# Gathering the pairs' rows by features in fp32, and a second early load of two weight rows

### What is the reference?

```python
def moe(x, router_w, router_b, w1, b1, w2, b2):          # x: 288 tokens x 1024, 32 experts, top 4
    logits = xt @ router_w + router_b
    vals, idx = lax.top_k(logits, TOP_K)
    combine = jnp.sum(one_hot(idx, N_EXPERTS) * softmax(vals)[..., None], axis=1)
    for e in range(N_EXPERTS):
        gu = xt @ w1[e] + b1[e]                          # 1024 -> 2 * 1024
        gate = jnp.minimum(gu[:, :D_FF], 7.0)
        lin = jnp.clip(gu[:, D_FF:], -7.0, 7.0)
        out = (gate * sigmoid(1.702 * gate) * (lin + 1.0)) @ w2[e] + b2[e]
        acc = acc + combine[:, e:e + 1] * out
# before it: RMSNorm, one input projection, conv and pool mixers, output projection, RMSNorm
# after it: residual add and the final RMSNorm; all data fp32
```

### Which lines change?

Before, a gather ran `place` as the stationary operand against high and low fp32r parts of the normed rows (ten matmuls of 512 columns), a copy went to SBUF, and eight transposes turned the result. Now the rows themselves are stationary in fp32 and `place` is moving, so that the result comes out by features: per pair sixteen matmuls of 128 rows and eight of 32 rows, 128 columns each. The high and low parts are no longer made. The space given up (16 KB of each partition) takes `late`, two of four w1 rows per partition (2 MiB) of a unit of pair 13, loaded in the front behind `held`; the loop over pairs runs one time less and the seventh double period is written out. The final gain's load moves from the front to behind the last weights.

```diff
-        x_acc = sb("x_acc", [P, NTILE, D])
-        x_norm = sb("x_norm", [P, NTILE, D])
-        work = sb("work", [P, 8, D])
+        rows_all = sb("rows_all", [P, 15, D])
+        x_norm = rows_all[:, 0:2]
+        x_acc = rows_all[:, 2:5]
+        late = rows_all[:, 5:9].rearrange("p (j a) n -> p j (a n)", j=2)
+        gain = rows_all[:, 6]
+        work = rows_all[:, 7:15]
-        gain = sb("gain", [P, D])
...
+            def load_late():
+                rows = exp_w1[0][PAIRS * 2 - 6, 0:4 * P, :]
+                nc.sync.dma_start(late, rows.rearrange("(p j) n -> p j n", j=4)[:, 0:2]).then_inc(late_landed, 16)
...
-                with nc.sync.Fori(1, HALF - 1) as m:
+                with nc.sync.Fori(1, HALF - 2) as m:
                     h = reg(nc.sync, r * HALF + m, ROUNDS * HALF)
                     load_period(h, 0, m * 2)
                     load_period(h, 1, m * 2 + 1)
+                h6 = reg(nc.sync, r * HALF + HALF - 2, ROUNDS * HALF)
+                load_period(h6, 0, PAIRS - 4)
+                load_period(h6, 1, PAIRS - 3, kept=True)
...
             load_held()
             sp.wait_ge(z_conv_made, 1)
-            nc.sync.dma_start(gain[:], final_norm_g[None, :].to_broadcast([P, D])).then_inc(g_final_landed, 16)
+            load_late()
...
             load_last(reg(nc.sync, more * HALF + HALF, ROUNDS * HALF))
+            nc.sync.dma_start(gain_final, final_norm_g[None, :].to_broadcast([P, D])).then_inc(g_final_landed, 16)
...
-            def gather_half(c):
-                own = slice(c * BANK, (c + 1) * BANK)
-                for t in range(2):
-                    mm(psum[:, 6 + c, :], place[:, t], x_high[:, t, own], start=(t == 0), stop=False)
-                for t in range(2):
-                    mm(psum[:, 6 + c, :], place[:, t], x_low[:, t, own], start=False, stop=False)
-                return mm(psum[:, 6 + c, :], place[0:2 * NS, 2], x_low[0:2 * NS, 2, own], start=False, stop=True)
             def gather(h, b):
                 pe.wait_ge(place_ready, 2 * h + b + 1)
...
                 for c in gather_order(h, b):
                     if c == 0:
                         pe.wait_ge(back_read, 2 * h + b)
-                    gather_half(c).then_inc(g_ready, 1)
-            def turn_gathered(h, b):
-                for c in range(2):
-                    pe.wait_ge(g_read, 4 * h + 2 * b)
                     for k in range(4):
                         at_col = (4 * c + k) * P
-                        last = nc.tensor.transpose(psum[:, 6 + c, k * P:(k + 1) * P],
-                                                   gathered_rows[:, at_col:at_col + P], ident[:])
-                    last.then_inc(gt_ready, 1)
+                        for t in range(2):
+                            mm(psum[:, 6 + c, k * P:(k + 1) * P], x_norm[:, t, at_col:at_col + P], place[:, t].bitcast(F32),
+                               start=(t == 0 and k == 0), stop=False, skip_group_check=True)
+                    for k in range(4):
+                        at_col = (4 * c + k) * P
+                        last = mm(psum[:, 6 + c, k * P:(k + 1) * P], samples_norm[:, at_col:at_col + P],
+                                  place[NS:2 * NS, 2].bitcast(F32), start=False, stop=True, skip_group_check=True)
+                    last.then_inc(g_ready, 1)
...
-                        weights = held if kept and j < 2 else ring_w1[:, slot]
+                        weights = own if kept and j < 2 else ring_w1[:, slot]
...
                     second_product(h, b, 8 if b else 2, 0)
-                    turn_gathered(h + b, 1 - b)
                     second_product(h, b, 9 if b else 3, 1)
...
+                period(h6, 1, kept=(late, late_landed, 4))
...
-                    A(gathered_rows[:, c * BANK:(c + 1) * BANK], psum[:, 6 + c, :], ACT.Copy).then_inc(g_read, 1)
-            def copy_gathered_t(h, b):
-                for c in range(2):
-                    act.wait_ge(gt_ready, 4 * h + 2 * b + c - 1)
                     for k in range(4):
                         gain_gathered(4 * c + k, psum[:, 6 + c, k * P:(k + 1) * P]).then_inc(gt_read, 1)
```

More of the change, by code:

```diff
@@ L96, in hybrid_moe_layer @@
         held = sb("held", [P, 2, 2 * F])
-        x_acc = sb("x_acc", [P, NTILE, D])
-        x_norm = sb("x_norm", [P, NTILE, D])
-        x_norm_at = nc.sbuf_base - 4 * NTILE * D
-        work = sb("work", [P, 8, D])
-        work_at = nc.sbuf_base - 4 * 8 * D
+        rows_all = sb("rows_all", [P, 15, D])
+        rows_at = nc.sbuf_base - 4 * 15 * D
+        x_norm = rows_all[:, 0:2]
[3 more added lines that the diff above has]
+        work = rows_all[:, 7:15]
+        work_at = rows_at + 4 * 7 * D
         bias_rows = sb("bias_rows", [P, 3, BANK])
         bias_at = nc.sbuf_base - 4 * 3 * BANK
-        gain = sb("gain", [P, D])
         back = sb("back", [P, 2, T], F32R)
@@ L164, in hybrid_moe_layer @@
         assert at <= back_half and KC * CL >= D
-        flat_work = work[:].rearrange("p a n -> p (a n)")
+        flat_rows = rows_all[:].rearrange("p a n -> p (a n)")
+        flat_work = flat_rows[:, 7 * D:15 * D]
+        gain_final = held[:, 0, 0:D]
         flat_h = flat_work[:, 0:3 * D]
@@ L168, in hybrid_moe_layer @@
         logit_parts = flat_r[:, 0:T]
[L169 to L174, removed]
+        x_raw = flat_rows[:, 0:KD * T].rearrange("p (k n) -> p k n", k=KD)
+        first_at = KD * T
+        x_first = flat_rows[:, first_at:first_at + NTILE * D].rearrange("p (t n) -> p t n", t=NTILE)
+        pooled_at = first_at + KC * T
+        c_gate = flat_rows[:, first_at:pooled_at].rearrange("p (k n) -> p k n", k=KC)
+        p_t = flat_rows[:, pooled_at:pooled_at + NG * PL].rearrange("p (k n) -> p k n", k=NG)
+        assert first_at + NTILE * D <= 6 * D and pooled_at + NG * PL <= 6 * D
         rms_b = gain[:, 0:T]
@@ L181, in hybrid_moe_layer @@
         x1_t = w2_flat[:, x1_at:x1_at + KD * T].rearrange("p (k n) -> p k n", k=KD)
-        x1_sq = flat_h[:, 0:KD * T].rearrange("p (k n) -> p k n", k=KD)
+        x1_sq = flat_work[:, 2 * D:2 * D + KD * T].rearrange("p (k n) -> p k n", k=KD)
         assert x1_at + KD * T <= back_half
@@ L205, in hybrid_moe_layer @@
                      for i, own in enumerate((2 * 2 * KC * T - KC * T, 2 * 2 * KC * T - KC * T + BANK, 6 * D + 1536))]
[L207 to L211, removed]
+        gate_act = work[:, 2, :].rearrange("p (b n) -> p b n", b=2)
+        sig = work[:, 3, :].rearrange("p (b n) -> p b n", b=2)
+        samples_first = work[0:NS, 5, :]
+        samples_norm = x_acc[NS:2 * NS, 2, :]
+        samples_out = work[0:NS, 2, :]
+        SQUARE_ROWS = (0, 1, 3)
         gathered_t = work[:, 4, :].rearrange("p (k e n) -> p k e n", k=KD, e=2)
-        gathered_rows = work[:, 7, :]
         h_t = work[:, 5, :].rearrange("p (k e n) -> p k e n", k=KD, e=2)
@@ L217, in hybrid_moe_layer @@
         y_low = nc.alloc_sbuf_tensor_at("y_low", [P, YN, BANK], F32R, offset=work_at + 4 * 7 * D)
-        z_conv = flat_h[:, 0:KC * T].rearrange("p (k n) -> p k n", k=KC)
-        z_conv_parts = nc.alloc_sbuf_tensor_at("z_conv_parts", [P, KC, 2 * T], F32R, offset=work_at + 4 * KC * T)
+        z_conv = flat_work[:, 2 * D:2 * D + KC * T].rearrange("p (k n) -> p k n", k=KC)
+        z_conv_parts = nc.alloc_sbuf_tensor_at("z_conv_parts", [P, KC, 2 * T], F32R, offset=rows_at + 4 * first_at)
+        assert first_at + KC * 2 * T <= 5 * D
         HIGH, LOW = slice(0, T), slice(T, 2 * T)
@@ L235, in hybrid_moe_layer @@
         assert last_s + NG * NS <= 6 * D + 1024
-        squared = (w2_flat[:, conv_at:conv_at + D], gain[:], w2_flat[:, conv_at:conv_at + D])
+        squared = (w2_flat[:, conv_at:conv_at + D], gain, w2_flat[:, conv_at:conv_at + D])
         LOW_ON_DVE = (0,)
@@ L281, in hybrid_moe_layer @@
         held_landed = sem("held_landed")
+        late_landed = sem("late_landed")
         bias_landed = sem("bias_landed")
@@ L334, in hybrid_moe_layer @@
         x_norm_ready = sem("x_norm_ready")
[L335 to L339, removed]
+        samples_moved = sem("samples_moved")
         most_read = sem("most_read")
@@ L355, in hybrid_moe_layer @@
         g_ready = sem("g_ready")
-        g_read = sem("g_read")
-        gt_ready = sem("gt_ready")
         gt_read = sem("gt_read")
@@ L384, in gather_order, with normed @@
             return (0, 1) if isinstance(h, int) and h + b == 1 else (1, 0)
-        def high_of(t):
-            return x_high_samples[0:NS] if t == 2 else x_high[:, t, :]
+        def normed(t):
+            return samples_first if t == 2 else x_norm[:, t, :]
         def high_buffer(c):
@@ L437, in _ @@
         def _(sp):
-            nc.sync.dma_start(x_acc[:, 0, :], x_prompt[0][0:P, :]).then_inc(x_landed[0], 16)
+            nc.sync.dma_start(x_first[:, 0, :], x_prompt[0][0:P, :]).then_inc(x_landed[0], 16)
             for j, col in enumerate(IN_COLUMNS):
@@ L619, in _ @@
             sp.wait_ge(final_act, 3)
```

(133 more changed lines are left out.)

### What did one profiled run look like?

One profiled execution on the slowest core, in us unless ns is written; L12 is line 12 of the kernel. 1 busy time (PEld: TensorE's weight loads), 2 busy tenths in 40 slices (PEclk: granted clock), 3 DMA queues, 4 the chain that ended last, 5 costly groups with the idle time before them and its releaser, 6 DMA issues.

```text
span 1024.8 us, 11399 instructions
## 1 busy us (share of the span) xinstructions
PE 962.6 (94%) x4627; PEld 414.8 (40%) x4627; DVE 307.9 (30%) x529; ACT 179.6 (18%) x375; POOL 73.5 (7%) x63
## 2 busy tenths in 40 slices
PE   8999999999999998989898998989899898999996
PEld 8999433333343333323232333323233333333332
DVE  5898422131313222221213122131312222131212
ACT  5355411202020201001020100102020100101012
POOL 5985000000000000000000000000000000000000
PEclk9999999999999999999999999999999999999998
DMA  9878999999999999999999999999999999999995
GB/s 321 314 318 340 363 409 423 439 403 440 423 435 425 435 435 427 435 422 437 425 435 426 434 432 427 434 426 434 428 432 436 426 435 423 434 424 433 422 417 182
DMA packets 31805, 420.36 MB, mean 410 GB/s; under 512 B 4203, under 2 KB 4747, under 8 KB 13462
## 3 DMA queue, kind: packets, MB, share of 16 engines
q1 hardware_dynamic: 31275, 418.70, 97.1%
q10 hardware_dynamic: 498, 1.24, 0.3%
HBM read 418.62 MB, written 1.49 MB: 410 GB/s over the span
## 4 chain that ended last, share of the span: by engine, by line
PE 51%; DMA 45%; SPq 1%; issue 1%; ACT 0%; ACTq 0%; DVE 0%; POOL 0%; POOLq 0%; DVEq 0%
DMA ring<-in_exp_w 42%; PE psum L925 23%; PE psum L943 11%; DMA out<-work 2%; PE psum L721 2%; PE psum L723 2%; PE psum L722 2%; PE psum L818 1%; PE psum L995 1%; PE psum L755 1%; PE psum L754 1%; PE psum L753 1%; SPq L493 1%; PE psum L820 1%; PE psum L821 1%; PE psum L866 1%
## 5 line engine op out<-in xcount | busy, mean ns | idle before, releaser
L925 PE MATMUL psum<-ring,work 128*64 128x512 f32 x2032 | 465.2, 607 | 39.3 <-DMA ring<-in_exp_w 38.4
L925 PEld LDWEIGHTS psum<-ring,work 128*64 128x64 f32 x2032 | 140.1, 139 | 318.2 <-issue 260.4
L943 PE MATMUL psum<-ring,work 128*64 128x512 f32 x896 | 198.4, 595 | 7.2 <-DMA ring<-in_exp_w 7.2
L943 PEld LDWEIGHTS psum<-ring,work 128*64 128x64 f32 x896 | 64.4, 137 | 124.4 <-issue 124.4
L1326 ACT ACTIVATE work<-work 128x512 f32<-128x512 f32 x32 | 20.2, 630 | 510.0 <-DVE work L1672 505.9
L1660 DVE TENSOR_TENSOR x_acc<-x_acc,psum 128x512 f32<-128x512 f32 (+1 forms) x84 | 53.7, 678 | 167.2 <-PE psum L996 167.2
L1687 DVE SCALAR_TENSOR_TENSOR y_low<-psum,gate_of,y_high 128x512 fp32r<-128x512 f32 x32 | 23.9, 751 | 252.5 <-ACT y_high L1334 251.8
L1672 DVE TENSOR_SCALAR work<-psum 128x512 f32<-128x512 f32 x32 | 22.1, 690 | 190.7 <-PE psum L925 190.7
L1842 POOL TENSOR_TENSOR x_norm<-x_acc,gain 32x512 f32<-32x512 f32 x1 | 1.3, 1267 | 915.9 <-DVE x_acc L1738 915.9
L1273 ACT ACTIVATE work<-psum,vecs 128x128 f32<-128x128 f32 x128 | 35.2, 382 | 108.2 <-PE psum L866 101.7
L1334 ACT ACTIVATE y_high<-psum,gate_of 128x512 fp32r<-128x512 f32 x32 | 21.9, 688 | 104.0 <-PE psum L943 66.0
(11 more groups left out here) (258 smaller groups left out, 808.6 us busy)
## 6 DMA issues: line engine op xcount, KB each, us to landing
ring<-in_exp_w SPq DMA_DIRECT2D x54, 4096.0 KB, 30.6
ring<-in_exp_w SPq DMA_DIRECT2D x74, 2048.0 KB, 25.5
ring<-in_exp_w SPq DMA_DIRECT2D x16, 1024.0 KB, 26.4
ring<-in_w_in SPq DMA_DIRECT2D x3, 2048.0 KB, 20.6
ring<-in_w_out SPq DMA_DIRECT2D x1, 4096.0 KB, 12.9
held<-in_exp_w SPq DMA_DIRECT2D x1, 2048.0 KB, 11.9
ring<-in_exp_w SPq DMA_DIRECT2D x4, 512.0 KB, 12.6
ring<-in_w_in SPq DMA_DIRECT2D x3, 512.0 KB, 8.9
```

Source lines behind the costliest of these rows:

```text
L925: last = mm(psum[c * SLOTS:(c + 1) * SLOTS, bank, :], gathered_t[:, 4 * kk + j, e, :], weights[:, j, (2 * g + c) * BANK:(2 * g + c + 1) * ...
L943: last = mm(psum[e * SLOTS:(e + 1) * SLOTS, 4 + c, :], h_t[:, 4 * i + j, e, :], ring_w2[:, slot, e, j, c * BANK:(c + 1) * BANK], start=Fal ...
```

### What were the times without the change?

| what | value |
|---|---|
| time, median of 3 (lowest to highest) | 1025.79 us (1025.78 to 1026.59) |
| the profiled execution's own time | 1026.47 us |
| its span in the trace | 1024.8 us |
| TensorE (PE) busy | 962.6 us, 94% |
| VectorE / ScalarE / GpSimd busy | 307.9 / 179.6 / 73.5 us |
| mean granted TensorE clock | 0.987 |
| bytes moved, mean rate | 420.36 MB, 410 GB/s |
| rate in slices 1 to 4 of 40 (25.6 us each) | 321, 314, 318, 340 GB/s |
| rate in slices 12 to 39 | 417 to 440 GB/s |
| chain that ended last | PE 51%, DMA 45%; loads of the ring alone 42% |

### What was expected?

The prediction took the weight stream as the bound, with TensorE's longer gathers fitting in its slack: 1025.8 us less 4.9 us for the bytes, plus 0.4 us for tighter waits, gives 1021.3 us, range 1018 to 1036 us.

### Faster or slower?

New time over old: 0.9975, so close to no change.

The changed kernel takes 1023.69 us (median; 1023.12 to 1024.71) against 1026.18 us before in the same comparison, a ratio of 0.9975 with a 95% interval of 0.9967 to 0.9983: 2.5 us faster, 1.7 to 3.4 by the interval. The profiled execution has a span of 1021.7 us (1024.8 before).

A forecast was written before the change was run, and what follows sets the result against it.

The forecast's parts named there:

- The weight stream bounds the kernel, so its bytes set the end: Between 400 and 800 us DMA is busy throughout at 431 GB/s; 2.10 MB less in the stream saves 4.9 us.
- The bytes cost nothing in the front: In the front, the 2.10 MB fill time when the rate is only 314 to 340 GB/s; counted as no cost.
- A gather takes 6.2 us, 2.5 us more: On TensorE, each new fp32 gather takes an estimated 6.2 us, against 3.7 us for the old gather and transposes.
- The parts of the sum: For one gather: 48 records at 0.112 us plus four switches at 0.2 us make 6.2 us.
- These 2.5 us fit into the slack of 4.4 us in each pair, so they cost only 0.4 us: TensorE's 4.4 us slack per 58.4 us pair absorbs the longer gather; only 0.4 us is lost to tighter waits.
- a margin of 0.4 us: Amount the forecast gave back, over the whole kernel, for waits that get tighter.
- The other side, 1044 us, if every record kept the pace of the old fp32 gather (0.175 us): Gathers take 8.4 us, 4.7 us more, 70 us over 15; TensorE then bounds the kernel, ending near 1044 us.
- The range, 1018 to 1036 us: Predicted span for the whole kernel's time around 1021.3 us; chance 0.63 for faster by over 0.2%.

### Why was the prediction right in direction and range, and where its sum was off?

The forecast was 1021.3 us, 4.5 us faster than the 1025.8 us it started from; measured were 1023.69 against 1026.18 us, 2.5 us faster. The main cause of the outcome: 2.10 MB of weights moved out of a transfer-bound stream into the front, which is worth about 5 us, less about 2.7 us that the longer gather costs right behind the front, nearly all of it at the first of the fifteen gathers (one for each pair from pair 1 on). Both terms were measured apart. With the early load alone taken out the kernel took 1029.31 us, 5.6 us more. With the gathers for pairs 1, 2, 13, 14 and 15 brought down from 6.1 to about 3.6 us it took 1020.97 us, 2.7 us less; in its trace the stream was 0.2 us ahead of the changed kernel's when 50 MB had moved, 2.7 us at 55 MB (155.1 against 157.8 us, right behind the gather for pair 1) and 2.8 us at 310 MB as at 410 MB, so the last three gathers have no part in it.

- *The weight stream bounds the kernel, so its bytes set the end: right.* The rate between 400 and 800 us stayed at 430 to 432 GB/s. With the old gather and 2.10 MB fewer in the stream the kernel was faster than before by a ratio of 0.9956, 4.5 us, against 4.9 us by the rate.
- *The bytes cost nothing in the front: no loss seen.* From 80 to 110 us the rate rose from 320 to 372 GB/s, and with the early load in place but five gathers shortened the kernel was 5.4 us faster than before (1020.97 against 1026.35 us), no less than the 4.9 us of the bytes.
- *A gather takes 6.2 us, 2.5 us more: right in size.* It took 6.13 us. The parts of the sum were not, and that they cancel is luck: 128-row records followed each other every 0.124 us, not 0.112 (a pace read from transposes), while the eight 32-row matmuls and the switches around them took 2.2 us in all, where the sum has 2.6.
- *These 2.5 us fit into the slack of 4.4 us in each pair, so they cost only 0.4 us: the step that failed.* The slack was read between 400 and 800 us and taken to hold from the first pair on. Behind the front TensorE has none: in the changed kernel it waits for no weights from 130 to 390 us. There a longer gather delays every load that waits for TensorE to use up a unit. Whether that costs time hung on how far ahead the loads were issued. Behind the front it is little: the last load in flight landed 3.1 us after the next had been issued, the longer gather cut that to 1.5 us, and the rate fell to 310 GB/s for 10 us (398 before); with that gather short again it was 3.8 us and 424 GB/s. From 220 to 390 us it was at least 7.6 us, and the same longer gather left the rate at 429 to 435 GB/s. What the stream lost early it did not make up, since it is the bound later. Against a margin of 0.4 us, this cost 2.7 us.
- *The other side, 1044 us, if every record kept the pace of the old fp32 gather (0.175 us): did not come.* In the new order, with eight 32-row records in a run, these took 0.135 us each; so the slow pace went with alternating blocks and not with the 32-row matmuls themselves. What in the alternation costs the time, the change of rows or the new block of PSUM that comes with it, was not separated.
- *The range, 1018 to 1036 us: it holds the measured time, but says nothing for the step that failed.* Its width to the slow side came from the case of 1044 us, which is another mechanism.

That the other gathers are free is shown in two ways: shortening all fifteen gave 1021.98 us, no better than shortening five, and behind the last three of the five the stream gained nothing. A run with only the first two, or only the first, shortened was not made, so their share rests on the traces of one execution each. Not tried either is a kernel that keeps the old, short gather for pairs 1 and 2 and loads early as well, since the space for the early load is that of the old gather's parts.

### What carries over to other kernels?

A consumer's slack in the steady state of a transfer-bound loop need not hold behind a front that has filled the buffers. There the consumer can run without gaps, so that work added to it delays the release of buffers. Whether that leaves the transfers idle is read from the queue: compare the issue of the next load with the landing of the last one in flight, in windows right behind the front. Here, right behind the first gather, 3.8 us between the two kept the rate at 424 GB/s, 3.1 us gave 398, and 1.5 us gave 310.

### What did the runs show of the hardware?

In the changed kernel a 32-row weight load in fp32 took nearly as long as one of 128 rows: 186 and 191 ns on average, in these lines of the groups by shape.

```profile
L836 PEld LDWEIGHTS psum<-place,rows_all 128*128 128x128 f32 x480 | 55.8, 191 | 14.0 <-issue 12.2
L840 PEld LDWEIGHTS psum<-place,rows_all 32*128 32x128 f32 x240 | 28.9, 186 | 3.6
```

The Trainium skill, in "TensorE: Matmul & The Clock Gate", section "LDWEIGHTS (loading the stationary operand)", says that a load's time goes by its columns and not by its rows. The trace agrees with that. By its formula, columns over 1.2, an estimate for 128 columns is about 107 ns; that is far under the 191 ns measured here for fp32, and the measurement decides.

Eight records of 32 rows in a run cost 1.08 us, 0.135 us each, little more than the 0.124 us of 128-row records. Where two matmuls of 128 rows and one of 32 alternated, in the kernel before, a record cost 0.175 us on average. At that pace the 48 records of a gather would take 8.4 us, an estimate, against the 6.13 us measured in the grouped order; a gather in the alternating order was not run.
